# Squares first, block 0's keys earlier, scores without the values, eight result buffers: one change to a two-layer hybrid backbone on Trainium2

### What is the reference?

```python
for l in range(DEPTH):                      # DEPTH = 2
    hx = modulate(rmsnorm(x, norm_mix[l]), sh1, sc1)      # same for the context h
    # one input projection, split: retention q,k,v,g | latent q, latent kv, rotary key | pool u
    #  retention: bidirectional, chunks of 128, 4 heads of 64, rotary q and k, head norm, silu gate
    #  latent attention: 8 heads, scores (q_nope.k_nope + q_pe.k_pe) / sqrt(96), softmax, values of 64
    #  pooling: 4 groups, centred means over windows 2, 4, 8, 16, then a 64x64 matrix a group
    x = x + g1 * (concat(ret, mla, pool) @ w_out[l])
    x = x + g2 * (square(relu(modulate(rmsnorm(x, norm_mlp[l]), sh2, sc2) @ w_ff1[l])) @ w_ff2[l])
    # the context h likewise, in the first layer only
return rmsnorm(x, norm_final)
```

### Which lines change?

Five edits, and the waits that follow from them. (1) In layer 0 the sums of block 2 no longer stand in the opening list; block 0's iteration has the last five parts of block 1 and the squares of block 2 merged with its keys and values, and ends with the sums of block 2. Block 0's keys stand behind block 1's sums and first three parts. (2) In iterations 1 and 2 the squares of block b + 2 come ahead of the parts of block b + 1 instead of behind them. (3) In layer 0 the pooled means of block 0 come ahead of the folded product. (4) The last five value tiles are merged with the eight w steps of the last block, the tiles 8 to 12 come last; the first scores wait for the keys, not for the values, and free three banks, the second scores three more; the first product with the values waits for these. (5) Eight ost tiles in turn instead of four; the other four were allocated already.

```diff
-        out += norm_sums(0, "mix") + norm_parts(0, "mix") + norm_sums(1, "mix") + norm_parts(1, "mix") + norm_sums(2, "mix")
+        out += norm_sums(0, "mix") + norm_parts(0, "mix") + norm_sums(1, "mix")
...
-            nrm = norm_parts(b + 1, "mix") + [("G", b + 2, i, "mix") for i in range(4) if b < 3] if 1 <= b < 4 else []
+            nrm = [("G", b + 2, i, "mix") for i in range(4) if b < 3]
+            if b == 0:
+                out += norm_parts(1, "mix")[0:3]
+                nrm = norm_parts(1, "mix")[3:8] + nrm
+            elif b < 4:
+                nrm += norm_parts(b + 1, "mix")
...
-        if l == 0 and b in (1, 2):
-            out += [("E", b + 2, "mix"), ("A", 3 + b)]
+        if l == 0 and b < 3:
+            out += [("E", b + 2, "mix")] + ([("A", 3 + b)] if b else [])
...
-    out += merge(shared(2) + shared(3) + shared(4) + shared(5), folded + pool(qblocks[0]))
+    out += merge(shared(2) + shared(3) + shared(4) + shared(5), folded + pool(qblocks[0]) if l else pool(qblocks[0]) + folded)
...
-            out += [("w", b, oc) for oc in range(8)] + V[8:]
+            out += merge([("w", b, oc) for oc in range(8)], V[13:]) + V[8:13]
...
-            k_ = 4 * p_ + made[p_] % 4
+            k_ = made[p_] % 8
...
                     if c == 0:
-                        e.wait_ge(*s.at("act", ("Vt", l, NT - 1)))
-                        e.wait_ge(*s.at("dve", ("Vt", l, NT - 2)))
-                        e.wait_ge(*s.at("pool", ("vones", l)))
-                        for b in range(7):
+                        e.wait_ge(*s.at("act", ("K", l, 4, 7)))
+                        e.wait_ge(*s.at("pool", ("kpe", l, 4)))
+                    if c < 2:
+                        for b in range(3 * c, 3 * c + 3):
                             free(b)
...
                 elif st[0] == "V":
...
+                    if c == 0:
+                        e.wait_ge(*s.at("act", ("Vt", l, 11)))
+                        e.wait_ge(*s.at("dve", ("Vt", l, 12)))
+                        e.wait_ge(*s.at("pool", ("vones", l)))
...
-        for k in range(4):
+        for k in range(8):
             e.wait_ge(*s.at("out%d" % k, tile_in[k]))
```

### What does the profiler show before the change?

One profiled execution on the slowest core, in us unless ns is written; L12 is line 12 of the kernel. 1 busy time (PEld: TensorE's weight loads), 2 busy tenths in 40 slices (PEclk: granted clock), 3 DMA queues, 4 the chain that ended last, 5 costly groups with the idle time before them and its releaser, 6 DMA issues.

```text
span 2293.7 us, 40876 instructions; the slowest of 8 cores (2281.0 to 2293.7 us)
## 1 busy us (share of the span) xinstructions
PE 1978.8 (86%) x14524; PEld 999.4 (44%) x14778; DVE 1191.4 (52%) x2028; ACT 1118.3 (49%) x1374; POOL 188.8 (8%) x243
## 2 busy tenths in 40 slices
PE   1678878899987999999998877789988799999995
PEld 0234334555543454554553433345554344444442
DVE  1465566222235666656677655722213656655667
ACT  2544456989986211112137344589999721111123
POOL 1013131000000000000000122300000000000000
PEclk9989989999998999999999989899999899999998
DMA  9714112420062245454100321210002322222004
GB/s 174 169 33 75 28 34 53 73 41 2 2 91 39 44 56 84 65 74 74 19 10 10 54 54 38 58 20 2 2 2 38 56 37 38 37 37 37 1 1 147
DMA packets 85953, 109.42 MB, mean 48 GB/s; under 512 B 8128, under 2 KB 62912, under 8 KB 85504
## 3 DMA queue, kind: packets, MB, share of 16 engines
q0 software_dynamic: 67968, 71.05, 21.0%
q1 hardware_dynamic: 17792, 35.75, 4.9%
HBM read 169.18 MB, written 8.39 MB: 77 GB/s over the span
## 4 chain that ended last, share of the span: by engine, by line
PE 70%; ACT 10%; DVE 8%; issue 7%; DMA 4%; POOL 0%; DVEq 0%; ACTq 0%; POOLq 0%; SPq 0%
PE psS L524 52%; PE psO L524 8%; PE psT L524 6%; ACT PT L885 6%; PE psO L805 3%; DVE X L468 3%; DMA wadaA<-w_ada 2%; ACT sqn L885 1%; DVE tmpn L1130 1%; DMA WpTf<-wpoolT 1%; ACT H L885 1%; DVE tmp L1130 1%; DMA rope<-ropeP 1%; DVE psS L1101 1%; DMA wadaC<-w_ada 0%
## 5 line engine op out<-in xcount | busy, mean ns | idle before, releaser
L885 ACT ACTIVATE PT<-psS 128x1536 bf16<-128x1536 f32 (+1 forms) x392 | 532.9, 1479 | 51.6 <-PE psS L524 48.3
L468 DVE SCALAR_TENSOR_TENSOR X<-psS,modT,X 128x512 f32<-128x512 f32 (+1 forms) x581 | 406.8, 719 | 105.7 <-PE psS L524 85.8
L524 PE MATMUL psS<-H,W 128*128 128x512 bf16 (+1 forms) x1931 | 424.1, 373 | 25.1 <-ACT H L885 22.3
L885 ACT ACTIVATE rl<-psS 128x512 f32<-128x512 f32 (+1 forms) x246 | 141.0, 573 | 583.1 <-PE psS L524 577.6
L524 PE MATMUL psS<-h,W 128*128 128x512 bf16 (+1 forms) x1936 | 422.9, 367 | 2.4 <-issue 0.2
L524 PE MATMUL psS<-qTh,kTm 128*128 128x512 bf16 (+1 forms) x1065 | 293.6, 378 | 40.2 <-ACT PT L885 30.6
L1101 DVE TENSOR_TENSOR h<-rl 128x512 bf16<-128x512 f32 (+1 forms) x288 | 190.1, 661 | 257.9 <-ACT rl L885 257.7
L524 PEld LDWEIGHTS psS<-H,W 128*128 128x128 bf16 x1968 | 194.5, 99 | 240.5 <-issue 38.7
L524 PEld LDWEIGHTS psS<-h,W 128*128 128x128 bf16 x1976 | 192.6, 98 | 209.0 <-issue 1.6
L805 PEld LDWEIGHTS psO<-vaug,PT 128*128 128x128 bf16 x4640 | 188.9, 98 | 117.2 <-issue 46.4
L805 PE MATMUL psO<-vaug,PT 128*128 128x65 bf16 x4640 | 205.3, 194 | 18.9 <-DVE otok L1101 12.2
(11 more groups left out here) (282 smaller groups left out, 1951.9 us busy)
## 6 DMA issues: line engine op xcount, KB each, us to landing
W<-w_ff POOLq DMA_DIRECT2D x32, 1024.0 KB, 10.7
wadaB<-w_ada POOLq DMA_DIRECT2D x12, 1024.0 KB, 10.1
X<-xT SPq DMA_DIRECT2D x4, 2048.0 KB, 15.2
rope<-ropeR SPq DMA_DIRECT2D x16, 512.0 KB, 3.4
outT<-ost SPq DMA_DIRECT2D x32, 256.0 KB, 2.4
wadaC<-w_ada POOLq DMA_DIRECT2D x6, 1024.0 KB, 9.8
wadaA<-w_ada POOLq DMA_DIRECT2D x4, 1024.0 KB, 26.3
rope<-ropeP SPq DMA_DIRECT2D x8, 512.0 KB, 3.7
```

The costliest lines, as they stand in the source:

```text
L468: return e.scalar_tensor_tensor(out=X[:, oc, t0:t0 + n], in0=src, scalar=mod(l, gvi, oc, 1 if bi == 0 else 0), in1=X[:, oc, t0:t0 + n], op ...
L524: return e.matmul(out, lhsT, rhs, start=start, stop=stop)
L885: return e.activation(out=out, in_=in_, func=func, **kw)
```

### What were the times without the change?

| | us |
|---|---|
| median of 3 runs | 2292.92 (2290.29 to 2294.88) |
| the profiled execution's own time | 2295.24 |
| its span, slowest core (core 0) | 2293.7 |
| spans of the eight cores | 2281.0 to 2293.7 |
| PE busy in the span | 1978.8 (86%) |
| DVE, ACT, POOL busy | 1191.4, 1118.3, 188.8 |

### What was predicted before the run?

TensorE makes 70% of the chain, so time is to be had only where it stands still or runs slow. Gains of 8.8 + 2.5 + 1.4 + 1.6 = 14.3 us take the median from 2292.92 to 2278.6, range 2271 to 2287.

### Did it help?

Faster: a run takes 0.74% less time than it did.

The changed kernel takes 2277.98 us (median of 15 runs) against 2293.79 for the kernel before on the same chip. The ratio is 0.9926, with a 95% interval of 0.9912 to 0.9940, that is 13.8 to 20.2 us less. Some executions of any kernel here run in a slower state, in which the cores of one die have a lower granted clock; ratios and intervals leave those runs out. The forecast was 2278.6. The profiled execution took 2278.31 us with a span of 2276.8 us; the slowest core is now core 5, where it was core 0, and the eight spans go from 2264.2 to 2276.8.

What follows compares the result with a forecast made beforehand.

Steps and rivals of the forecast that it cites:

- Edit 1: Layer 0's head: block 0's keys ahead of block 2's sums; block 1's keys start at 87.3, not 82.38; costs 5.0 us.
- Edit 2: Head, iterations 1 and 2: with squares first, the waits for them go and sums run warm; 7.1 and 6.7 us gained.
- I take no wait there: Iterations 1 and 2: TensorE does not wait for the next block's last normalized group; sums and adaLN product, 2.9 us, stand between.
- rival D: Head, iterations 1 and 2: filled TensorE keeps the higher clock, 1.5 us a block, 3.0 more; 2275.6 us; chance 0.14.
- Rival A: Head: squeezed normalized parts end 3 us after the adaLN product per iteration, head gains only 3; 2284.4 us; chance 0.15.
- C's delay of block 1's keys: Head: ScalarE held by block 0's keys; slower if delay plus trails reach 21 us, giving 2297.7 us; chance 0.05.
- Edit 3: Layer 0, after the states: pooling fills TensorE's 2.31 us wait for WpT; 2.5 us gained, bounds 0.3 and 3.5.
- B's 0.3: Filled waits only move: pooling first brings 0.3 us, transfers bind the end (0 gained); 2282.4 us; chance 0.16.
- Edit 4: Before attention: first scores without waits on values; 1.1 us gained in layer 0, 0.3 in layer 1; bounds 0 and 2.3.
- Nothing after the head gives it back: Behind the head: weights load relative to TensorE's steps, so later stages lose none of the gain; no size of its own.
- Edit 5: End, eight result buffers: last sixteen results take 14.0 us at 299 GB/s, not 15.6; 1.6 gained, bounds 0 and 2.8.
- One sign that I had set as "wrong": End of the kernel: the last result still 3 us behind the last ost would show the prediction wrong.

Runs made afterwards that it cites:

- squares_only: Squares first in iterations 1 and 2, with the opening list as before, against the kernel before: 2280.80 us, ratio 0.9939 [0.9927, 0.9952].

### Why was the prediction right, and where its steps were not?

The total came within 0.6 us of the forecast, and the sum of the marks within 0.5 of the 14.3. That is closer than the steps were, and the closeness is in part luck. By its own steps:

**Edit 1, 5.0 lost.** Right in kind and in place. Block 0's keys at 67.58 (forecast near 66.7), Wvu behind the eighth part of block 1, block 1's keys at 86.92 (87.3). The chain is the forecast one: ScalarE held until Wk's keys are there, VectorE behind it, then Wvu, then the squares. Measured: 3.9 to 4.1 us up to block 1's keys, 4.0 to 5.2 up to block 4's. Alone it takes 7.8 in the median, of which 1.6 lie in a stage that the sum did not look at (block 4's keys to the query latents).

**Edit 2, 13.8 gained.** Measured 14.8 by squares_only. The two waits and the slow sums went, as forecast. Wrong was "I take no wait there": TensorE waits 2.18 and 1.98 us for the last H (2.2 and 2.1 over the cores), at and just over the 2 us that I had set as a sign of being wrong, and the keys behind it run at the lower clock. The blocks are shorter than forecast all the same, 17.5 and 20.6 us against 18.9 and 21.0. Over the cores they are 8.2 and 7.0 us shorter than before, and this can be taken apart. TensorE is busy 2.4 us less in block 1 (16.9 to 14.5) and 2.6 less in block 2, where the sum had 1.7 for each; the other 0.7 and 0.9 are rival D's mechanism, some half of its 1.5 a block. It is idle 5.8 and 4.4 us less: the waits for the squares went, which were 6.4 and 5.0 over the cores (core 0, from which I read, has 5.4), the waits for H came, and the key rotation waits 1.6 and 1.5 us less for ScalarE's copy of the keys, a term that the sum did not have. Block 3, which the sum left as it was, takes 1.3 us more than before, as idle time and not as clock. Rival A's squeeze is real at 2 us an iteration, not at the 3 that it needed; C's delay of block 1's keys came at 4 us, with no 21 in sight.

**Edit 3, 2.5 gained.** Right: 2.1 by the marks, 3.0 by the median [0.7 to 5.3]. In the changed kernel 1.45 remain in that stage, beside the 0.8 to 1.8 that a shorter head gives back there. ckvn of block 1 comes 2.0 us behind the start of WpT, not 4. B's 0.3 for this edit is out, and so is its 0 for the end.

**Edit 4, 1.4 gained.** The step itself came true: the first scores 1.4 us closer in layer 0 (forecast 1.1, of it 0.56 for the waits where I took 0.5), 0.8 to 1.0 in layer 1, where I took 0.3. There the idle time of TensorE, 0.29 us, was the wrong bound: over the cores the query is 0.2 us earlier behind the first X, and from the query's eviction to the scores it is 1.51 us instead of 2.04. What failed is the sentence "Nothing after the head gives it back": layer 0's MLP does, 1.2 us in the change, and edit 4 by itself is worth nothing that can be measured.

**Edit 5, 1.6 gained.** Measured 2.0 to 2.4 by the marks, 3.7 by the median [1.4 to 5.7]. The mechanism is right: no wait, the transfers set the end. The term was mis-sized by a little, and not where it looks. The 14.0 us for the last sixteen results came true: 13.7 to 14.2 over the cores, in the four kernels with the edit. But the time before was read from core 0 as 15.6, and over the cores it is 16.1. And the 14.0 rests on two errors that cancel. I put the transfers at 299 GB/s, and took 328 for the most, from stretches in which VectorE did not feed them without a break; fed so, they moved 308 to 404, mean 353. I allowed nothing for the first transfer to get going and the last to drain, which brings the sixteen down to 310. The Trainium skill, DMA: Bandwidth & Descriptors, Specifications, gives a limit of about 358 GB/s for one NeuronCore; the mean of 353 agrees, single stretches of 2 us here stood above it. The estimate from it, 11.7 us for the sixteen, did not come: they took 13.5 on core 5. One sign that I had set as "wrong" also came, the last result 3 us behind the last ost: it is 4.1. The sign was badly chosen, for in all four kernels with the edit this distance grew (3.8 to 4.2, from 2.8 to 3.0 in the others) while the end came sooner.

So the total is near in part because misses cancelled: the head brought 1.1 us more than forecast (4 lost, 8.2 and 7.0 gained, 1.3 given back, where 5.0, 7.1 and 6.7 stood) and the end 0.6 more, the stage of edit 3 1.05 less, and edit 4's 0.4 and 0.7 more at the scores went with the 1.2 given back.

### What carries over to other kernels?

When a step is pulled forward, give it its own place on each engine: early keys on TensorE were worth 2.4 us, the same keys with their eviction pulled forward on ScalarE cost 4, because work that fed a later step (Wvu, the squares) stood behind it in ScalarE's and VectorE's order. Work that needs only old data belongs ahead of work that trails the running step, and what the freed wait uncovers is the sum of everything that stood behind it: here a wait for H and, on some cores, one for weights. A transfer rate read where the feeding engine waits is a rate of the feeding, not a limit of the queues; and a limit of the queues is not yet the time of a short burst, which also has a start and a drain. Where a stall is followed by slow matmuls, compare all cores before naming the slow row as the loss: here two patterns with quite different rows took the same time.

### What did the runs show of the hardware?

- The end of the kernel, eight cores writing results from SBUF at once: 353 GB/s on core 5 over 10 us, single stretches of 2 us from 308 to 404, DMA share 1.03 to 1.07; sixteen results of 256 KB took 13.5 us from the first one's being ready to the last landing, 310 GB/s. Landing took 2.7 us (median of all results) where it was 2.4 before.
- The same sixteen matmuls behind the same 4.66 us of waiting took 4.95 to 5.03 us on 33 cores and 6.37 to 6.39 on 23, in the seven kernels without edit 4 in layer 0, and 6.44 to 6.50 on all 40 cores of the five with it. How much of a row runs at the lower clock is not given by the length of the stall alone.
- The wait list ahead of the first scores: with some ten semaphores to wait for, the scores start 1.78 us (layer 0, over the cores) and 2.04 us (layer 1) behind the start of the first query's eviction, with some six 1.24 and 1.51: about 0.5 less in both layers. That the number of waits makes the difference was not tried by itself.
